# A two-layer diffusion trunk: row division on VectorE, another order in the first projection chunk, and one closing stage with its gate moved into the expert blocks

### What does this kernel compute?

```python
def rmsnorm(x, g):
    return x * rsqrt(mean(x * x, -1) + EPS) * g

def gla_layer(hx, hc, w_in, w_gate, b_gate, norm_g, w_out, need_ctx):     # layer 1, last one
    q, k, v, gate, lf, lb = split(h @ w_in)      # for h = hx and hc; 1024 x (6*512 + 32)
    log_decay = log_sigmoid(lr @ w_gate[d] + b_gate[d]) / 16
    ...

def moe(h, router_w, router_bias, w1, w3, w2):   # 16 experts, top 2
    for e in range(16):
        he = silu(h @ w1[e]) * (h @ w3[e])
        y = y + gates[:, e:e + 1] * (he @ w2[e])
    return y

for i in range(2):
    mx, mc = silu(c) @ w_mod[i] + b_mod[i], silu(c_ctx) @ w_mod[i] + b_mod[i]
    sh1x, sc1x, g1x, sh2x, sc2x, g2x = split(mx, 6)            # the same six of mc
    hx = rmsnorm(x, norm_g[i, 0]) * (1 + sc1x) + sh1x          # hc from ctx alike
    ox, oc = attn_layer(...) if i == 0 else gla_layer(hx, hc, ...)
    x = x + g1x * ox
    hx2 = rmsnorm(x, norm_g[i, 1]) * (1 + sc2x) + sh2x
    x = x + g2x * moe(hx2, ...)                                # ctx alike in layer 0
return rmsnorm(x, final_g)
```

### What was edited?

In the projection stage the rows are divided by their root mean square by VectorE instead of ScalarE (a scalar product). In the first chunk all low parts of the rows come ahead of the low parts of the weights, and no modulation pieces are added; the table `beside` spreads the 64 pieces over the five other chunks (16, 12, 18, 9, 9), and three of the eight sums are taken at other steps. In the expert blocks of layer 1 the copy of a result out of its bank becomes a product with layer 1's gate row G2, one instruction for each half of the partitions; the overflow blocks do likewise. The combining stage of layer 1 and the closing stage become one: the gathered rows enter x by two scalar-tensor-tensor passes, and root, division and store run tile by tile. Semaphore declarations are left out below.

```diff
--- before.py
+++ after.py
@@ -1236,7 +1236,9 @@
             dve.wait_ge(S.down_done, b + 1)
             if b >= 2:
                 dve.wait_ge(S.y_stored[b % 2], 32 * (b // 2))
-            dve.tensor_copy(B.y[:, b % 2, :], ps[:, 4 + b % 2, :]).then_inc(S.y_ready, 1)
+            for h, part in enumerate(self.groups):
+                ins = dve.tensor_tensor(B.y[part, b % 2, :], ps[part, 4 + b % 2, :], T.mod(0, G2)[part, h * HALF:(h + 1) * HALF], ALU.mult)
+            ins.then_inc(S.y_ready, 1)
 
         then, lists = Steps(dve, S.list_step), RouteBuffers(T, 1)
         turned(0)
@@ -1875,7 +1877,10 @@
                     dve.wait_ge(g_turned, n + 1)
                     dve.tensor_copy(B.gT, ps[:, 4, :].rearrange("p (k n) -> p k n", n=P)).then_inc(gT_ready, 1)
                     dve.wait_ge(y_psum, n + 1)
-                    dve.tensor_copy(B.y[:, 0, :], ps[:, 5:7, :].rearrange("p b n -> p (b n)")).then_inc(y_ready, 1)
+                    if i == 0:
+                        dve.tensor_copy(B.y[:, 0, :], ps[:, 5:7, :].rearrange("p b n -> p (b n)")).then_inc(y_ready, 1)
+                    else:
+                        dve.tensor_tensor(B.y[:, 0, :], ps[:, 5:7, :].rearrange("p b n -> p (b n)"), T.mod(0, G2), ALU.mult).then_inc(y_ready, 1)
                 if blk < P:
                     dve.memset(B.rows[blk:P, 0, :], 0.0).then_inc(rest_zero, 1)
                 repeated(dve, tile)
@@ -1963,9 +1968,9 @@
     ident = f(KEEP + K_ID, P)
 
     pieces = [(m, k) for m in range(len(GLA_SUMS)) for k in range(KD)]
-    beside = [[0] * 4 + [2] * 4, [1] * 4 + [2] * 4, [2] * 4 + [1] * 4, [2] * KD, [1] * KD, [1] * KD]
-    total_at = {(1, 1): 0, (1, 5): 1, (2, 2): 2, (2, 5): 3, (3, 1): 4, (3, 5): 5, (5, 1): 6, (5, 5): 7}
-    kept_by = {2: 2, 3: 4}
+    beside = [[0] * KD, [2] * KD, [2] * 4 + [1] * 4, [3, 3] + [2] * 6, [2] + [1] * 7, [2] + [1] * 7]
+    total_at = {(1, 1): 0, (1, 5): 1, (2, 2): 2, (3, 1): 3, (3, 4): 4, (4, 1): 5, (5, 1): 6, (5, 6): 7}
+    kept_by = {2: 2, 3: 3}
 
     gate_at = {(0, 2): (0, 0), (0, 3): (0, 1), (0, 4): (0, 2), (0, 5): (0, 3), (1, 1): (1, 0), (1, 2): (1, 1), (1, 5): (1, 2), (1, 6): (1, 3)}
     emptied_at = {2: 0, 3: 1, 5: 2, 6: 3}
...
@@ -2108,18 +2113,12 @@
                     act.activation(rstd[:, n:n + 1], ss[:, n:n + 1], ACT.Sqrt).then_inc(std_ready, 1)
                     if n >= 1:
                         evacuate_xn(n - 1)
-                    act.wait_ge(rstd_ready, n + 1)
-                    act.activation(y[:, n, 0, :], X[:, n, :], ACT.Copy, scale=rstd[:, n:n + 1]).then_inc(xn_ready, 1)
                 evacuate_xn(NT - 1)
 
                 def high(c):
                     T.wait_chunk(act, ("in", 1, c))
                     for k in range(KD):
-                        if c == 0:
-                            act.wait_ge(h_ready, k + 1)
-                            act.activation(hT[:, 0, k, :], xnT[:, k, :], ACT.Copy).then_inc(h_high, 1)
-                        if c >= 1:
-                            act.wait_ge(w_used, KD * (c - 1) + k + 1)
+                        act.wait_ge(w_used, KD * (c - 1) + k + 1)
                         act.activation(w[:, 0, k, :], T.chunk(("in", 1, c))[:, k, :], ACT.Copy).then_inc(w_high, 1)
                         if c >= 1 and k >= 2 and (c - 1, k - 1) in total_at:
                             keep(total_at[c - 1, k - 1], c - 1)
@@ -2157,7 +2156,11 @@
 
                 act.wait_ge(lr_landed, 32)
                 act.activation(w_lr2[:, 0], w_lr, ACT.Copy).then_inc(lr_high, 1)
-                high(0)
+                T.wait_chunk(act, ("in", 1, 0))
+                for k in range(KD):
+                    act.wait_ge(h_ready, k + 1)
+                    act.activation(hT[:, 0, k, :], xnT[:, k, :], ACT.Copy).then_inc(h_high, 1)
+                    act.activation(w[:, 0, k, :], T.chunk(("in", 1, 0))[:, k, :], ACT.Copy).then_inc(w_high, 1)
                 act.wait_ge(lr_done, 1)
                 for d in range(2):
                     ins = act.activation(lrT[32 * d:32 * d + RANK, :], ps[32 * d:32 * d + RANK, 4, :], ACT.Copy)
@@ -2166,7 +2169,7 @@
                     high(c)
                     evacuate(c - 1)
                 keep(total_at[5, 1], 5)
-                keep(total_at[5, 5], 5)
+                keep(total_at[5, 6], 5)
                 evacuate(5)
                 for stored in row_stored:
                     act.wait_ge(stored, 16 * (len(GLA_SUMS) // 2))
@@ -2187,7 +2190,8 @@
                     dve.wait_ge(ss_ready, n + 1)
                     dve.tensor_scalar(ss[:, n:n + 1], ss[:, n:n + 1], 1.0 / D, EPS, ALU.mult, ALU.add).then_inc(var_ready, 1)
                     dve.wait_ge(std_ready, n + 1)
-                    dve.reciprocal(rstd[:, n:n + 1], rstd[:, n:n + 1]).then_inc(rstd_ready, 1)
+                    then(dve.reciprocal(rstd[:, n:n + 1], rstd[:, n:n + 1]))
+                    dve.tensor_scalar(y[:, n, 0, :], X[:, n, :], rstd[:, n:n + 1], None, ALU.mult).then_inc(xn_ready, 1)
 
                 def modulate(k):
                     for v_, tokens in enumerate((slice(0, SEQ), slice(SEQ, NT * P))):
@@ -2204,6 +2208,11 @@
                 dve.tensor_tensor(w_lr2[:, 1], w_lr, w_lr2[:, 0].bitcast(F32), ALU.subtract).then_inc(lr_low, 1)
                 dve.wait_ge(xn_evac, NT)
                 modulate(0)
+                for k in range(KD):
+                    if k + 1 < KD:
+                        modulate(k + 1)
+                    dve.wait_ge(h_high, k + 1)
+                    dve.tensor_tensor(hT[:, 1, k, :], xnT[:, k, :], hT[:, 0, k, :].bitcast(F32), ALU.subtract).then_inc(h_low, 1)
 
                 def modulation(m, k):
                     to, h = acc[:, m % 2, :], k // 4
@@ -2241,11 +2250,6 @@
 
                 for c in range(6):
                     for k in range(KD):
-                        if c == 0:
-                            if k + 1 < KD:
-                                modulate(k + 1)
-                            dve.wait_ge(h_high, k + 1)
-                            dve.tensor_tensor(hT[:, 1, k, :], xnT[:, k, :], hT[:, 0, k, :].bitcast(F32), ALU.subtract).then_inc(h_low, 1)
                         dve.wait_ge(w_high, KD * c + k + 1)
                         dve.tensor_tensor(w[:, 1, k, :], T.chunk(("in", 1, c))[:, k, :], w[:, 0, k, :].bitcast(F32),
                                           ALU.subtract).then_inc(w_low, 1)
@@ -2477,38 +2481,59 @@
 
 def final_stage(T):
     nc, t, f = T.nc, T.t, T.f
-    X, g_row, y = f(XR, NT, D), f(HI, D), f(HI + D, XT, D)
-    ss, rstd = f(HI + 3 * D, XT), f(HI + 3 * D + XT, XT)
+    X, y, g_row = f(XR, NT, D), f(HI, XT, 2, D), f(HI + 5 * D, D)
+    ss, rstd = f(HI + 6 * D, XT), f(HI + 6 * D + XT, XT)
+    gate, slot = f(KEEP + K_GATE, 2, NT), f(KEEP + K_SLOT, 2, NT).bitcast(U32)
+    before = 32
     with ExitStack() as ctx:
-        g_landed, ss_ready, var_ready, std_ready, y_ready, stored, step = T.sems(
-            ctx, *[f"f_{n}" for n in ("g_landed", "ss_ready", "var_ready", "std_ready", "y_ready", "stored", "step")])
+        g_landed, tile_done, ss_ready, var_ready, std_ready, out_ready, stored, step = T.sems(
+            ctx, *[f"f_{n}" for n in ("g_landed", "tile_done", "ss_ready", "var_ready", "std_ready", "out_ready", "stored", "step")])
         with nc.Block() as block:
+            @block.gpsimd
+            def _(pool):
+                for n in range(XT):
+                    for m in range(2):
+                        pool.indirect_dma_start(y[:, n, m, :], None, T.y_dram,
+                                                bass.IndirectOffsetOnAxis(ap=slot[:, m, n:n + 1], axis=0)).then_inc(T.y_landed[n], 16)
+
             @block.sync
             def _(sp):
                 sp.dma_start(g_row, t["final_g"].partition_broadcast(P)).then_inc(g_landed, 16)
                 for n in range(XT):
-                    sp.wait_ge(y_ready, n + 1)
-                    sp.dma_start(T.out[0, n * P:(n + 1) * P, :], y[:, n, :]).then_inc(stored, 16)
-                sp.wait_ge(g_landed, 16)
+                    sp.wait_ge(out_ready, n + 1)
+                    sp.dma_start(T.out[0, n * P:(n + 1) * P, :], y[:, n, 0, :]).then_inc(stored, 16)
                 sp.wait_ge(stored, 16 * XT)
 
             @block.scalar
             def _(act):
                 for n in range(XT):
-                    act.activation(y[:, n, :], X[:, n, :], ACT.Square, accum_out=ss[:, n:n + 1]).then_inc(ss_ready, 1)
-                act.wait_ge(var_ready, 1)
-                act.activation(rstd, ss, ACT.Sqrt).then_inc(std_ready, 1)
+                    act.wait_ge(tile_done, n + 1)
+                    act.activation(y[:, n, 0, :], X[:, n, :], ACT.Square, accum_out=ss[:, n:n + 1]).then_inc(ss_ready, 1)
+                    act.wait_ge(var_ready, n + 1)
+                    act.activation(rstd[:, n:n + 1], ss[:, n:n + 1], ACT.Sqrt).then_inc(std_ready, 1)
 
             @block.vector
             def _(dve):
                 then = Steps(dve, step)
```

(27 more changed lines are left out.)

### What did one profiled run look like?

How to read it: one execution, slowest core, us unless ns; L and a number is a source line. 1 busy time by engine, 2 the same in 40 slices (tenths; PEclk the granted TensorE clock), 3 DMA queues, 4 the chain that set the end, 5 groups by cost and what they waited for, 6 DMA issues and landing times. The chain is left out here.

```text
span 1413.6 us, 13629 instructions
## 1 busy us (share of the span) xinstructions
PE 1134.3 (80%) x5165; PEld 729.8 (52%) x5165; DVE 666.5 (47%) x1046; ACT 498.1 (35%) x716; POOL 94.3 (7%) x86
## 2 busy tenths in 40 slices
PE   4899987896965799999996279998863599777880
PEld 2677653565434578888885136774431333233330
DVE  1533215545135599888884487754432232111113
ACT  3422223443012567777773543533201010000001
POOL 0000003020001100000000301100000000000001
PEclk9999987898985899999998579999976599999995
DMA  9664328330018689999981845752026699999983
GB/s 373 242 237 179 119 78 318 134 120 3 0 31 370 245 322 395 412 416 414 414 352 45 277 172 196 247 183 83 13 110 251 241 368 388 399 399 407 407 352 111
DMA packets 68289, 347.17 MB, mean 246 GB/s; under 512 B 12288, under 2 KB 16512, under 8 KB 51452
## 3 DMA queue, kind: packets, MB, share of 16 engines
q1 hardware_dynamic: 51534, 297.31, 54.0%
q0 software_dynamic: 10000, 35.93, 7.1%
q10 hardware_dynamic: 6690, 13.05, 2.5%
HBM read 325.51 MB, written 20.76 MB: 245 GB/s over the span
## 5 line engine op out<-in xcount | busy, mean ns | idle before, releaser
L1587 PE MATMUL ps<-upper_split,low_split 128*128 128x512 f32 x768 | 190.3, 401 | 9.0 <-DVE low_split L1723 6.6
L1587 PEld LDWEIGHTS ps<-upper_split,low_split 128*128 128x128 f32 x768 | 147.0, 194 | 41.4 <-DVE low_split L1723 7.9
L488 PE MATMUL ps<-upper_split 128*128 128x512 f32 x576 | 138.8, 399 | 6.3 <-DVE upper_split L594 3.3
L488 PEld LDWEIGHTS ps<-upper_split 128*128 128x128 f32 x576 | 108.7, 191 | 37.8 <-issue 10.8
L1713 DVE TENSOR_TENSOR upper_split<-upper,upper_split 128x2048 fp32r<-128x2048 f32 x48 | 107.6, 2285 | 8.5 <-ACT upper_split L1656 8.4
L1161 PE MATMUL ps<-ring,low 128*64 128x512 f32 x288 | 97.6, 650 | 15.8 <-DMA ring<-moe_w 14.1
L2073 PE MATMUL ps<-upper_split 128*128 128x512 f32 x432 | 108.2, 408 | 2.4 <-issue 1.6
L1713 DVE TENSOR_TENSOR ring_split<-ring,upper_split 128x2048 fp32r<-128x2048 f32 x46 | 103.3, 2286 | 9.1 <-ACT upper_split L1656 9.1
L1161 PE MATMUL ps<-upper,low 128*64 128x512 f32 x256 | 88.2, 639 | 20.6 <-DMA ring<-moe_w 12.9
L1656 ACT ACTIVATE upper_split<-upper 128x2048 fp32r<-128x2048 f32 x48 | 89.3, 1908 | 30.8 <-PE ps L1587 26.5
L2073 PEld LDWEIGHTS ps<-upper_split 128*128 128x128 f32 x432 | 82.7, 193 | 28.9 <-issue 10.5
(11 more groups left out here) (312 smaller groups left out, 1642.7 us busy)
## 6 DMA issues: line engine op xcount, KB each, us to landing
upper<-moe_w SPq DMA_DIRECT2D x52, 2048.0 KB, 18.6
ring<-moe_w SPq DMA_DIRECT2D x42, 2048.0 KB, 11.6
ring<-w_mod SPq DMA_DIRECT2D x14, 2048.0 KB, 7.6
ring<-w_mod POOLq DMA_DIRECT2D x16, 1024.0 KB, 5.9
ring<-gla_w_in SPq DMA_DIRECT2D x6, 2048.0 KB, 11.0
ring<-att_w_in SPq DMA_DIRECT2D x5, 2048.0 KB, 8.1
low<-moe_w SPq DMA_DIRECT2D x5, 2048.0 KB, 40.8
expert_rows<-low ACTq DMA_DIRECT2D x16, 512.0 KB, 10.5
```

The costliest lines, as they stand in the source:

```text
L488: ins = pe.matmul(ps[:, g, :], left, right, start=(k == 0 and m == 0), stop=(k == KD - 1 and m == 2))
L1587: ins = pe.matmul(ps[:, bank, :], tokens[:, part, k * P:(k + 1) * P], high[:, piece * HALF:(piece + 1) * HALF], start=(part == 0 and first ...
```

### How fast was the old version?

| | us |
|---|---|
| median of 3 runs | 1420.35 (1417.66 to 1420.37) |
| the profiled execution's own time | 1415.54 |
| its span in the profile | 1413.6 |
| busy in the span: TensorE (PE) | 1134.3, 80% |
| VectorE (DVE) | 666.5, 47% |
| ScalarE (ACT) | 498.1, 35% |
| GpSimd (POOL) | 94.3, 7% |
| projection matmuls (L2073), 432 | 108.2 |
| modulation pieces (L2220), 64 | 47.9 |

### What was expected?

No single bound: a serial chain of small steps in the tail, and TensorE waiting for VectorE in the projection head. Tail 5.2 us and head 4.6 us make 9.8 us less, 1410.6 us, range 1406.5 to 1416.0.

### Faster or slower?

New time over old: 0.9896, so faster.

The changed kernel takes 1402.54 us (median, 1401.09 to 1409.40) against 1418.96 us (1417.66 to 1420.37) of the kernel before in the same comparison. The ratio is 0.9896, 95% interval 0.9875 to 0.9918, so 11.6 to 17.7 us less.

The account below looks back on a forecast made before the run.

Parts of the forecast that it names:

- The projection stage: Projection head: 5.3 us kept from the second chunk's earlier start, 0.7 us given back at the end, net 4.6 us less.
- the tail: Kernel's end: two update passes per tile without scaling, 5.9 us gained, 0.7 us lost in the last expert block, net 5.2.
- The extra product in the last expert block: Expert blocks: each 0.69 us copy becomes two products; only the last block's extra 0.7 us lies on the path.
- First chunk: Projection head: without eight modulation pieces (5.8 us) and with weight differences behind the rows', it starts about 7 us earlier.
- The rows' division on VectorE: Projection head: scalar product of 0.75 us on VectorE instead of 1.15 us on ScalarE, but VectorE is busier; given 0.6 us.
- What survives at the second chunk: Projection head: second chunk waits for a gate bank VectorE empties; start moves from 850.48 to 845.2, so 5.3 us survive.
- Behind the second chunk's start: Rest of the projection head: the 5.3 us carry to the stage's end, less 0.7 us, net 4.6 us less.
- later last sum: Projection stage's end: the last modulation sum comes one step later, with its store at the end; 0.7 us back.
- The strongest way to a slower kernel: Chunks two to four: displaced pieces wait for weights ahead of gates, starving TensorE some 14 us, about 1425 us; slower 0.03.

### Why the direction was right and the size was not

The forecast was 9.8 us less, 1410.6 us with a range from 1406.5 to 1416.0 us. Measured were 1402.54 us, with a ratio that says 11.6 to 17.7 us less. The direction held, the time lies below the range. Distances in the traces are counted from the projection stage's first gather, its first transfer.

**The main cause** is the new tables of pieces and sums in the projection stage, which let VectorE empty the gate banks earlier; TensorE goes on only when VectorE has emptied the banks of its small gate products. The projection stage gives 8.7 us in the traces of before and after, where 4.6 us were forecast, and the tail 5.4 us net (6.1 us less behind its first gather, 0.7 us more ahead of it), where 5.2 us were forecast: 14.1 us together. With the projection part alone the kernel was 0.78% faster (0.50 to 1.06%), and with nothing but its new tables of pieces and sums 0.57% (0.33 to 0.81%). The tables alone take 7.9 us off the stretch from the stage's first gather to the next stage's first matmul. They do so in two ways: they take pieces out of VectorE's program ahead of the gate banks (ten instead of fourteen ahead of the fourth), and they move pieces that must wait for a sum of TensorE to a later place in that program, one of them from ahead of a gate bank to behind it.

Of the 8.1 us between the forecast and the measured median, 4.1 us are the projection stage and 0.2 us the tail. Another 1.4 us are the kernel before, which came out at 1418.96 us where the forecast subtracted from 1420.35 us. The other 2.4 us are found in no stage of the two traces.

**Tail, forecast 5.2 us net.** Right: 5.4 us. The forecast walked VectorE's program in its order, with 1.28 us a pass, and put the end of the last output pass 16.1 us behind the first gather; it came 15.94 us behind it. The extra product in the last expert block was to cost 0.7 us and did: 1.39 us for two products against 0.69 us for the copy, and 8.91 instead of 8.21 us from the start of that step to the tail's first gather. Merging the stages alone, with three update passes and the scaling kept, gave 3.1 us; the two update passes without scaling give the other 3.0 us.

**First chunk, forecast about 7 us earlier, measured 9.0 us.** The forecast took out eight pieces, 5.8 us. In the program only six of them, 4.4 us, stand ahead of the last low part of the rows; but seven low parts of the weights stand there too, 0.6 us each or 4.2 us, for which the forecast's 7 us leave about 1.2 us. With nothing but the pieces moved the first chunk started 4.4 us earlier, with nothing but the order of the low parts changed (which moves pieces and weights' low parts behind the rows') 8.4 us. The rows' low parts now come every 1.25 us instead of every 1.85 us. The rows' division on VectorE was given 0.6 us, and that fits: the first product with the turned rows comes 35.6 to 36.0 us behind the first gather in the three traces with the division on VectorE and 36.1 to 36.7 us in the five with it on ScalarE.

**What survives at the second chunk, forecast 5.3 us, measured 7.1 us.** The mechanism was right: TensorE waits for the fourth gate bank, and VectorE's work ahead of it sets when. With only the order of the low parts changed the first chunk started 8.4 us earlier, the wait ahead of the second chunk was 8.09 us instead of 0.79 us, and the kernel took 1417.44 us against 1417.65 us. With three more pieces taken from ahead of that bank in the changed kernel the wait fell from 4.05 to 1.72 us. The size was missed by 1.8 us. Four pieces fewer are 2.9 us. The rest is time in which VectorE itself stood idle in the kernel before, ahead of the fourth gate bank:

```profile
835.71 0.69 DVE L2250 TENSOR_TENSOR upper_split<-ring,upper_split 128x512 fp32r<-128x512 f32 x1 [2.84 <-ACT upper_split L2123]
...
841.13 0.69 DVE L2250 TENSOR_TENSOR upper_split<-ring,upper_split 128x512 fp32r<-128x512 f32 x1 [1.28 <-ACT upper_split L2123]
```

ScalarE makes the second chunk's high parts there, and the program lets it do so only when TensorE has used the same step's weights of the first chunk. With the first chunk earlier both waits, 4.1 us, are gone, and 2.9 and 4.1 us are the 7.1 us nearly. So the earlier first chunk does reach the second one, through VectorE's waits. How the forecast came to 5.3 us is not written out in it.

**Behind the second chunk's start: the step that failed.** The forecast carried the 5.3 us from there to the stage's end unchanged but for 0.7 us given back by a later last sum. That gave 4.6 us for the stage; it measured 8.7 us, 1.8 us of the difference at the second chunk's start and 2.3 us behind it. The forecast left out two waits of TensorE that stand in the trace of before, and the fall of the clock in the changed kernel; and it had the loss at the stage's end too small. The timeline of the kernel before, in the second chunk:

```profile
859.08 1.54 DVE L2220 SCALAR_TENSOR_TENSOR keep<-ring,keep 128x512 f32<-128x512 f32 x2 [6.60 <-issue]
...
873.38 1.54 DVE L2220 SCALAR_TENSOR_TENSOR keep<-ring,keep 128x512 f32<-128x512 f32 x2 [2.88 <-PE ps L2085]
...
876.76 0.69 DVE L2236 SCALAR_TENSOR_TENSOR low<-upper,ps 128x512 f32<-128x512 f32 x1
...
877.50 1.12 PE L2058 MATMUL ps<-low 17*128 17x512 f32 x2 [1.46 <-DVE low L2236]
878.55 4.62 PE L2073 MATMUL ps<-upper_split 128*128 128x512 f32 x12
...
884.77 1.40 PE L2073 MATMUL ps<-upper_split 128*128 128x512 f32 x5 [1.60 <-issue]
```

VectorE stands 6.60 us and then 2.88 us in front of a piece whose accumulator TensorE has yet to sum (the profile names no releaser for the first; the program waits there for TensorE's first sum), with gate banks behind it in the program. TensorE then stops for 1.46 and 1.60 us, and the 12 matmuls between take 4.62 us at a granted clock of 0.64; the same 12 took 3.01 us with the waits taken away. That is 4.7 us. In the kernel after, 16 pieces instead of 20 stand in the program ahead of the third chunk's steps, so both pieces that wait come two steps later. The second of them now stands behind the bank that held TensorE for 1.46 us, VectorE's waits ahead of the two pieces are 2.35 and 1.55 us, and all 4.7 us are gone. With the pieces beside the third chunk spread otherwise in the kernel before, so that the piece with the 2.88 us wait and two others came behind that bank, the stage took 4.0 us less and the kernel 0.42% less (0.22 to 0.62%). How much of it is the wait and how much the pieces' own time is open.

Against this stand two losses. Behind the 4.05 us wait ahead of the second chunk the granted clock is 0.67 for 8.4 us, and 24 matmuls take 8.25 us instead of 5.74 us: 2.5 us. With three pieces fewer ahead of the gate bank the wait was 1.72 us, the matmuls took 5.73 us, and the stage was 3.6 us shorter, more than the 2.3 us of wait. The Trainium skill, "TensorE: Matmul & The Clock Gate", section "What's actually happening", has the two levels of 1.2 and 2.4 GHz and an array that falls to the lower one when it idles; the trace agrees, with a granted clock of 0.67 behind the idle time and 1.00 later. The other loss is at the stage's end: TensorE is idle for 3.02 us there instead of 1.72 us, 1.3 us where 0.7 us were forecast for the later sum. From the last sum to the next stage's first matmul it is 5.4 us after and 5.5 us before, and a step less of matmuls, six of them or 1.4 us, runs in it. So 4.7 less 2.5 less 1.3 is 0.9 us; with a wait of 0.6 us for ScalarE at 856.80 that is gone too, this makes 1.5 us, and the stretch behind the second chunk's start did become 1.6 us shorter. The forecast had it 0.7 us longer.

**The strongest way to a slower kernel** was that displaced pieces wait for their weights ahead of the gates and starve TensorE in chunks two to four. It did not come: the third to sixth chunks of the kernel after show no wait of TensorE in the timeline from 870.56 to 944.56. VectorE does wait for the weights of a piece there, 4.35 us ahead of 885.60, but all gate banks are empty by then. TensorE's wait of 4.05 us ahead of the second chunk comes from VectorE's work ahead of a gate bank, in which VectorE has no wait for weights.

**What stays open.** The stretch from the next stage's first matmul to the tail's first gather is 428.3 to 431.6 us in the six traces without the products in the expert blocks (430.55 us before), and 433.06 and 432.14 us in the two with them. 0.7 us of that is the last block's. Whether the products cost more than that was not isolated, and these are single traces. Another part is the clock behind the stage border:

```profile
957.47 1.94 PE L2316 MATMUL ps<-keep,low 128*128 128x128 f32 x16 [1.72 <-PEq L1987]
```

```profile
947.57 3.65 PE L2320 MATMUL ps<-keep,low 128*128 128x128 f32 x16 [3.02 <-PEq L1992]
```

The first row is the kernel before, the second the kernel after, with a granted clock of 1.00 and 0.50. In the eight traces these 16 matmuls take 3.60 to 3.65 us behind 3.02, 2.99 and 1.94 us of idle time, 2.75 and 2.56 us behind 3.29 and 1.92 us, and 1.94 us behind 1.72, 1.93 and 2.69 us: idle time alone does not tell which it will be.

### What carries over to other kernels?

A gain at one hand-over is worth only what the next wait lets through: a first chunk 8.4 us earlier brought the second one only 2.5 us forward, since VectorE's program still held the gate bank, and slower matmuls behind the longer wait took that back. So list, for each wait of the busy engine, what stands ahead of its releaser in that engine's program order, and look above all for work that itself waits on the busy engine; moving such a piece and two others behind the hand-over gave 4.0 us in the stage and took nothing off any engine. Idle time of TensorE is to be priced with the matmuls behind it: here 4.05 us cost 2.5 us more, while behind 1.72 and 2.43 us the same matmuls kept their 5.73 us.

### What did the runs show of the hardware?

The scalar product of 1,024 float32 columns takes 0.75 us on VectorE and the product of two such tensors 1.22 us. The Trainium skill, "VectorE: DVE Perf Modes", section "The perf-mode tier table (the rule you actually need)", gives float32 copies and scalar products in SBUF twice the rate of tensor-tensor operations; the traces agree in direction, with 0.75 us against 1.22 us. Not expected was that the third and fourth of these scalar products take longer:

```profile
793.19 0.75 DVE L2194 TENSOR_SCALAR low<-keep,upper 128x1024 f32<-128x1024 f32 x1
...
798.19 0.75 DVE L2194 TENSOR_SCALAR low<-keep,upper 128x1024 f32<-128x1024 f32 x1
...
803.19 1.02 DVE L2194 TENSOR_SCALAR low<-keep,upper 128x1024 f32<-128x1024 f32 x1
...
805.62 1.01 DVE L2194 TENSOR_SCALAR low<-keep,upper 128x1024 f32<-128x1024 f32 x1
```

The same happened with the projection part of the change alone (0.75, 0.75, 1.03, 1.01 us). The slow two fall into a stretch in which GpSimd fills a tile (802.72 to 803.67) and issues the first transfers of the modulation biases and weights (from 803.96), and GpSimd does nothing beside the first two; that this is the cause was not tested.
